# Side work of a two-layer transformer kernel placed unit by unit, with a four-instruction rotation

### Which function is being tuned?

```python
for i in range(DEPTH):                       # 2 layers
    u = rms_norm(h, ln_mix_pre[i])
    m = nsa_mixer(u, ...) if i == 0 else mla_mixer(u, ...)
    h = h + rms_norm(m, ln_mix_post[i])
    u = rms_norm(h, ln_ffn_pre[i])
    h = h + rms_norm(swiglu(u, ...), ln_ffn_post[i])

# nsa: 16 heads of 64; the first 16 columns of q, ks, kw are rotated
#   o = gate0 * softmax(q kc) vc + gate1 * softmax(q ks) vs + gate2 * softmax(q kw) vw
# mla: 16 heads, 64 plain and 32 rotated columns
#   q = rms_norm(q_lat) w_q_up; k, v = rms_norm(kv_lat) w_kv_up; o = softmax(q k) v
# rope: [x1 cos - x2 sin, x2 cos + x1 sin]
```

### What does the change do?

1. **Placement.** The rules of `attend` on ScalarE and VectorE and `splits_0` to `splits_3` are replaced by `attend_nsa` and `attend_mla`, in which every unit's work is written out. On TensorE the fills follow tables keyed by unit and place (0, 1, 2 for the first, second, third fill), in place of rules. In NSA's turn 0 the compressed branch's three steps go to units 2, 4 and 7 in place of 3, 5 and 6.
2. **Rotation.** `rotate` calls a new `rope_heads`: two multiplications over both halves of the view at once, then a subtraction and an addition. It reads tables of cos and sin laid out for two query blocks, four heads and both halves. GpSimd writes them once with eight copies (four of 128x64, four of 128x128), behind the gains, and VectorE waits for them before its first rotation.
3. **Links.** In `rope`, which still does the keys' rotations, the first three multiplications and the subtraction no longer link.
4. `taken` in NSA gets a wait for the previous `out_sum`, since it can now come later relative to it.

The number of splits, products and copies stays the same.

```diff
             x1, x2 = view[..., 0:half], view[..., half:2 * half]
-            tally.link(dve.tensor_tensor(tmp(0), x1, c, ALU.mult))
-            tally.link(dve.tensor_tensor(tmp(1), x2, s, ALU.mult))
-            tally.link(dve.tensor_tensor(tmp(2), x2, c, ALU.mult))
+            dve.tensor_tensor(tmp(0), x1, c, ALU.mult)
+            dve.tensor_tensor(tmp(1), x2, s, ALU.mult)
+            dve.tensor_tensor(tmp(2), x2, c, ALU.mult)
             tally.link(dve.tensor_tensor(tmp(3), x1, s, ALU.mult))
-            tally.link(dve.tensor_tensor(x1, tmp(0), tmp(1), ALU.subtract))
+            dve.tensor_tensor(x1, tmp(0), tmp(1), ALU.subtract)
             ins = dve.tensor_tensor(x2, tmp(2), tmp(3), ALU.add)
...
+        def rope_heads(tally, m, view, last_sem=None):
+            dve = tally.eng
+            half = view.shape[-1] // 2
+            c, s = (a[:].rearrange("p t i r k -> p t i (r k)") for a in turns_of[m])
...
+            dve.tensor_tensor(by_cos, view, c, ALU.mult)
+            tally.link(dve.tensor_tensor(by_sin, view, s, ALU.mult))
+            dve.tensor_tensor(view[..., 0:half], by_cos[..., 0:half], by_sin[..., half:], ALU.subtract)
+            ins = dve.tensor_tensor(view[..., half:], by_cos[..., half:], by_sin[..., 0:half], ALU.add)
...
+            pool.wait_ge(sem("tables"), 2)
+            for m, step in (("nsa", 2), ("mla", 1)):
+                for to, tab in zip(turns_of[m], (cos, sin)):
+                    for t in range(T):
+                        src = tab[:, t, 0:16:step].unsqueeze(1).unsqueeze(1).to_broadcast([P, QUAD, 2, 16 // step])
+                        pool.tensor_copy(to[:, t], src).then_inc(sem("turn_tables"), 1)
...
-                        if n == 3:
+                        if n == (2, 3, 3, 3)[turn]:
                             cmp_scores(turn)
-                        if n == 5:
+                        if n == (4, 5, 5, 5)[turn]:
                             cmp_turn(turn)
-                        if n == 6:
+                        if n == (7, 6, 6, 6)[turn]:
                             cmp_values(turn)
...
             def up_fill(turn):
+                parts = ({(1, 1): (0,), (1, 2): (1,), (2, 0): (2, 3), (3, 1): (4,), (3, 2): (5,), (6, 2): (6,), (7, 1): (7,)},
+                         {(1, 0): (0, 1, 2), (1, 2): (3,), (4, 1): (4,), (4, 2): (5,), (6, 0): (6,), (6, 2): (7,)})[turn]
...
+            def attend_nsa():          # ScalarE
...
+                probs("nsa", 9)
+                queries_out("nsa", 2, 0, turned_at(1))
+                split_hi(act, NSA_OUT, SLOT, part=0)
+                exps("nsa", 11)
...
+                probs("nsa", 13)
+                cmp_probs(1)
+                q_out("nsa", 3, NSA_Q1 + 8)
+                exps("nsa", 15)
...
+            def attend_mla():          # ScalarE
...
+                keys_out(1, 0, turned_at(2))
+                split_hi(act, MLA_UP1 + 6, widths[0])
+                exps("mla", 4)
...
+                exps("mla", 7)
+                split_hi(act, MLA_UP1 + 7, widths[1])
...
+                keys_out(3, 2, turned_at(6))
+                split_hi(act, MLA_OUT + 2, SLOT, part=0)
+                split_hi(act, MLA_OUT + 2, SLOT, part=1)
+                exps("mla", 24)
...
+                exps("mla", 28)
+                piece_hi(act, 2, 1)
...
+            def attend_nsa():          # VectorE
...
+                masked("nsa", 8)
+                split_lo(dve, NSA_Q1 + 6, 3 * KVW)
+
+                masked("nsa", 9)
+                q_low(2)
+                out_cmp(0, 0)
+                out_sum(0, 0)
...
+                masked("nsa", 13)
+                cmp_masked(1)
+                split_lo(dve, NSA_OUT, SLOT, part=0)
...
+                masked("nsa", 16)
+                out_cmp(1, 0)
+                out_sum(1, 0)
+                q_low(3)
...
+            def attend_mla():          # VectorE
...
+                masked("mla", 17)
+                rotate("mla", 3)
+                taken("mla", 1, 0)
...
+                masked("mla", 27)
+                split_lo(dve, MLA_OUT + 2, SLOT, part=1)
...
```

More of the change, by code:

```diff
@@ L133, in trunk @@
         rope_tmp = sb("rope_tmp", [P, 4, 128])
+        turns_of = {m: [sb(f"{name}_{m}", [P, T, QUAD, 2, half]) for name in ("cos", "sin")]
+                    for m, half in (("nsa", 8), ("mla", 16))}
         eps = sb("eps", [P, 1])
@@ L1180, in q_fill @@
             def q_fill(turn):
+                parts = ({(0, 0): (0, 1), (1, 1): (1, 2), (1, 2): (2, 3), (2, 0): (3, 5), (2, 1): (5, 6), (3, 0): (6, 7), (3, 1): (7, 9), (4, 1): (9, 11), (4, 2): (11, 13), (5, 1): (13, 15), (6, 2): (15, 16)},
+                         {(1, 0): (0, 1), (1, 1): (1, 2), (2, 0): (2, 5), (2, 2): (5, 7), (3, 2): (7, 10), (4, 0): (10, 11), (4, 1): (11, 13), (5, 1): (13, 14), (5, 2): (14, 16)})[turn]
                 def fill(n, at_):
[L1183 to L1189, removed]
+                    if (n, at_) in parts:
+                        first, end = parts[n, at_]
+                        if first == 0:
+                            pe.wait_ge(sem("nsa_q_out"), (turn + 2) * 2 * T)
+                        q_part(NSA_Q1 + 3 * turn + 3, range(first, end))
                 return fill
@@ L1216, in fill @@
                         turn_piece(pe, s, 0)
-                    if turn == TURNS - 1 and step == 2 and at_ == 0:
+                    if turn == TURNS - 1 and (step, at_) == turned[1]:
                         pe.wait_ge(sem(f"{m}_out"), T * (TURNS - 2) + 2)
@@ L1226, in fill @@
                         wait_lo(pe, s, 1)
[L1227 to L1234, removed]
+                    for half, k in parts.get((step, at_), ()):
+                        if k % 4 == 0:
+                            take(pe, out_tile(n, half, k))
+                        if k == 0:
+                            wait_lo(pe, s, 0)
+                        out_product(n, s, 0, k, half)
                 return fill
@@ new lines, in cmp_exp, with probs, cmp_probs @@
+            def cmp_exp(turn):
+                act.wait_ge(sem("cmp_masked"), turn + 1)
+                act.activation(c4, c4, ACT.Exp, scale=-1.0).then_inc(sem("cmp_exp"), 1)
+            def probs(m, unit):
+                n = unit % UNITS
+                width = (2 if m == "nsa" else 1) * (n // QUAD + 1) * P
+                act.wait_ge(sem(f"{m}_turned"), unit + 1)
+                copy(probs_at[m][unit % 3][:, 0:width], bank[2 + n % 2][:, 0:width]).then_inc(sem(f"{m}_probsT"), 1)
+            def cmp_probs(turn):
+                act.wait_ge(sem("cmp_turned"), turn + 1)
+                copy(cT[0:CROWS, :], bank[5][0:CROWS, 2 * P:4 * P]).then_inc(sem("cmp_probsT"), 1)
@@ L1684, in _ @@
+            attend_nsa()
             output_norm_ffn(0, NSA_OUT, FFN0)
@@ L1803, in output_norm_ffn @@
                 taken(m, TURNS - 1, 1)
-                out_cmp(m, TURNS - 1, 1)
-                out_sum(m, TURNS - 1, 1)
+                if m == "nsa":
+                    out_cmp(TURNS - 1, 1)
+                    out_sum(TURNS - 1, 1)
                 piece_lo(dve, s, 3)
@@ L1910, in taken @@
                     return
+                if turn * T + t > 0:
+                    dve.wait_ge(sem("nsa_out"), 1 + turn * T + t)
                 f = fac[:, t, :, 1:3].rearrange("p i b -> p b i").unsqueeze(3).to_broadcast([P, 2, QUAD, HD])
@@ L1914, in taken, with out_cmp @@
                     .then_inc(sem("nsa_taken"), 1)
-            def out_cmp(m, turn, t):
-                if m == "mla":
-                    return
+            def out_cmp(turn, t):
                 dve.wait_ge(sem("cmp_values"), turn + 1)
@@ L1921, in out_cmp, with out_sum @@
                                   ALU.mult).then_inc(sem("cmp_taken"), 1)
-            def out_sum(m, turn, t):
-                if m == "mla":
-                    return
+            def out_sum(turn, t):
                 dve.wait_ge(sem("nsa_taken"), turn * T + t + 1)
```

532 lines of the change are left out of this document (346 added, 186 removed).

### Where does the old version spend its time?

One profiled execution on the slowest core, in us unless ns is written; L12 is line 12 of the kernel. 1 busy time (PEld: TensorE's weight loads), 2 busy tenths in 40 slices (PEclk: granted clock), 3 DMA queues, 4 the chain that ended last, 5 costly groups with the idle time before them and its releaser, 6 DMA issues.

```text
span 714.0 us, 10075 instructions
## 1 busy us (share of the span) xinstructions
PE 680.2 (95%) x3568; PEld 578.4 (81%) x3568; DVE 421.6 (59%) x882; ACT 403.4 (56%) x797; POOL 10.3 (1%) x32
## 2 busy tenths in 40 slices
PE   7999889899999999999998999997999999999996
PEld 6888888888778888888887988886878888888885
DVE  5786756687665455444468675454674444445555
ACT  6787767686564433333376577675663334444443
POOL 4000000000000000000000000000000000000000
PEclk9999999899999999999999999998999999999999
DMA  8944314124345555555543443533136454545531
GB/s 301 314 129 114 95 37 154 59 76 148 117 137 184 198 197 195 195 197 187 196 153 96 133 142 111 177 118 118 60 117 236 176 176 176 176 176 176 176 117 60
DMA packets 54481, 108.94 MB, mean 153 GB/s; under 512 B 2272, under 2 KB 16656, under 8 KB 54448
## 3 DMA queue, kind: packets, MB, share of 16 engines
q1 hardware_dynamic: 53536, 105.73, 44.0%
q0 software_dynamic: 912, 2.78, 1.2%
HBM read 107.46 MB, written 1.05 MB: 152 GB/s over the span
## 4 chain that ended last, share of the span: by engine, by line
PE 76%; DVE 10%; ACT 10%; issue 3%; DMA 1%; DVEq 0%; SPq 0%; ACTq 0%
PE bank L328 22%; PE bank L330 21%; PE bank L329 21%; PE bank L943 3%; DVE w_lo L320 2%; ACT act_hi L536 2%; ACT w_hi L311 2%; ACT s_sb L1440 1%; PE bank L921 1%; PE bank L996 1%; PE bank L805 1%; PE bank L1047 1%; DMA raw<-in_nsa_w_in 1%; ACT s_sb L392 1%; PE bank L866 1%
## 5 line engine op out<-in xcount | busy, mean ns | idle before, releaser
L320 DVE TENSOR_TENSOR w_lo<-raw,w_hi 128x2048 fp32r<-128x2048 f32 (+6 forms) x111 | 206.7, 1877 | 63.7 <-ACT w_hi L311 63.4
L328 PE MATMUL bank<-w_hi,act_lo 128*128 128x512 f32 (+4 forms) x504 | 193.7, 384 | 3.5 <-DVE w_lo L320 1.6
L330 PE MATMUL bank<-w_hi,act_hi 128*128 128x512 f32 (+4 forms) x504 | 188.8, 375 | 0.0
L329 PE MATMUL bank<-w_lo,act_hi 128*128 128x512 f32 (+4 forms) x504 | 188.5, 374 | 0.0
L311 ACT ACTIVATE w_hi<-raw 128x2048 fp32r<-128x2048 f32 (+6 forms) x112 | 174.3, 1576 | 9.4 <-PE bank L330 8.4
L328 PEld LDWEIGHTS bank<-w_hi,act_lo 128*128 128x128 f32 x504 | 95.4, 189 | 21.1 <-DVE w_lo L320 2.3
L330 PEld LDWEIGHTS bank<-w_hi,act_hi 128*128 128x128 f32 x504 | 95.1, 189 | 16.8
L329 PEld LDWEIGHTS bank<-w_lo,act_hi 128*128 128x128 f32 x504 | 95.4, 189 | 15.4
L1375 ACT ACTIVATE hidT_hi<-bank 128x512 fp32r<-128x512 f32 x20 | 11.9, 597 | 164.1 <-PE bank L805 164.1
L1822 DVE TENSOR_TENSOR hidT_lo<-bank,hidT_hi 128x512 fp32r<-128x512 f32 x20 | 13.8, 691 | 130.2 <-ACT hidT_hi L1375 130.2
L328 PE MATMUL bank<-w_hi,hidT_lo 128*128 128x512 f32 x160 | 63.3, 396 | 0.0
(11 more groups left out here) (243 smaller groups left out, 965.4 us busy)
## 6 DMA issues: line engine op xcount, KB each, us to landing
raw<-in_w_gate_up SPq DMA_DIRECT2D x44, 1024.0 KB, 5.3
raw<-in_w_down SPq DMA_DIRECT2D x22, 1024.0 KB, 4.9
raw<-in_nsa_w_in SPq DMA_DIRECT2D x5, 1024.0 KB, 7.5
raw<-in_w_q_up SPq DMA_DIRECT2D x8, 576.0 KB, 4.1
raw<-in_nsa_w_out SPq DMA_DIRECT2D x4, 1024.0 KB, 5.0
raw<-in_mla_w_out SPq DMA_DIRECT2D x4, 1024.0 KB, 5.0
raw<-in_mla_w_in SPq DMA_DIRECT2D x4, 768.0 KB, 4.5
raw<-in_nsa_w_in SPq DMA_DIRECT2D x6, 384.0 KB, 3.4
```

Source lines behind the costliest of these rows:

```text
L320: ins = dve.tensor_tensor(lo[:, cols], raw[s][:, cols], hi[:, cols].bitcast(F32), ALU.subtract)
L328: pe.matmul(dst, a_lo, b_hi, start=start, stop=False)
L329: pe.matmul(dst, a_hi, b_lo, start=False, stop=False)
L330: return pe.matmul(dst, a_hi, b_hi, start=False, stop=stop)
```

### What were the times without the change?

| | |
|---|---|
| three runs | 715.04, 712.62, 711.57 us; median 712.62 |
| profiled execution | span 714.0 us, mean granted TensorE clock 0.984; no separate time of it is given, so its span stands for it |
| TensorE (PE) busy | 680.2 us, 95% |
| VectorE (DVE) busy | 421.6 us, 59% |
| ScalarE (ACT) busy | 403.4 us, 56% |
| POOL busy | 10.3 us, 1% |
| NSA attention | 84 to 168 us: PE busy 76.21 of 84, granted clock 0.94 |
| MLA attention | 430 to 500 us: PE busy 62.74 of 70, granted clock 0.93 |

### What was expected?

TensorE was taken as bound in feed-forward, with gains only in and just ahead of attention: waits -9.8, clock -3.4, new waits +1.6, together -11.6 from span 714.0, giving 702.4, forecast 701 us; range 693.5 to 711.5.

### Did it help?

The kernel now needs 2.9% less time.

| | before | changed |
|---|---|---|
| median | 713.83 us (four executions, 711.57 to 716.91) | 693.4 us (693.03, 693.43, 693.57) |
| ratio | | 0.9711, 95% interval 0.9681 to 0.9741 |
| profiled execution | span 714.0 | 693.57, span 691.8 |
| mean granted clock | 0.984 | 0.994 |
| TensorE busy | 680.2 | 669.9 |

A fourth execution of the changed kernel took 1342.79 us at the full granted clock; it is left out of the median, and what held it up isn't known.

A forecast was written before the change was run, and what follows sets the result against it.

The forecast's parts named there:

- Clock, -3.4 forecast: Low-clock stretches at 120 to 136 and 484 to 501 us cost 3.4 each; one was counted as regained.
- Waits that go: TensorE's waits in and just ahead of both attention stages shrink, rotations and ropes included: 9.8 us in all.
- rotate(3): MLA: standing behind masked(17), it makes queries at the turn's start wait some 0.65 us, leaving 0.4 gained.
- The low end of the range: 693.5 us: some 2.5 under the 696 rival, if the waits of 1.71, 2.61 and 3.98 go entirely.
- New waits: Allowance of 1.6 us for all waits that surface when others shrink.
- the output weights' load: NSA: ScalarE reaches the weights' first half before exps(11), about 1.6 us sooner; cost between 0 and 1.6.
- q_out(3) ahead of exps(15): NSA turn 1 to 2: four copies, 1.6 us overlapped, of which 0.7 was expected to be seen.
- Rotation: Each saves 0.6 us where TensorE waits: 0.61 before 101.48, 0.5 before 420.58; keys' ropes ahead of attention 0.3.
- The waits only move: Rival: in attention ScalarE is as late as VectorE was, so only 1.5 us is gained, 711; chance 0.18.
- The clock comes back whole: Rival: both low-clock stretches in attention reach 1.00 and no new wait comes, 696; chance 0.18.
- GpSimd's copies: Rival: copies at about 42 to 46 us slow VectorE's part_lo by at most 2.4 us, 703.4; chance 0.05.
- Slower, ScalarE's bound: Rival: 21 splits moved ahead of exps outgrow ScalarE's 15.4 us idle time, adding 6.6: 717.5; chance 0.07.

The follow-up runs named there:

- e9: Changed kernel with three extra linked 256-element VectorE multiplications ahead of masked(10) in NSA: 697.12 us (693.75 to 698.03).
- e4: Changed kernel with the old rotation of six linked instructions and all rope links back, no tables or GpSimd copies: 698.91 us.
- e3: Changed kernel with both attention orders put back, keeping the new rotation, tables and missing links: 710.02 us, ratio 0.9955 to the kernel before.
- e14: Changed kernel with the rotation in six unlinked instructions, no tables and no GpSimd copies: 694.92 us.
- e6: Changed kernel with only ScalarE's order put back in both attentions: 703.79 us.
- e5: Changed kernel with only VectorE's order of side work put back in both attentions: 699.76 us.
- e15: The changed kernel itself, unaltered, run again in five executions on one chip: 693.97 us (693.45 to 694.50).
- e16: Changed kernel with NSA's second piece_lo ahead of a split and cmp_masked in unit 28, five executions on one chip: 692.13 us.
- e8: Changed kernel with NSA's second piece_lo moved ahead of a split and cmp_masked in unit 28: 692.37 us (691.42 to 693.70).
- e2: Changed kernel with MLA attention's order of all three engines put back: 700.71 us (698.82 to 701.36).
- e11: Changed kernel with nine extra linked 256-element VectorE multiplications ahead of masked(10) in NSA: 699.34 us.

### Why was the prediction short?

- **Clock, -3.4 forecast, -8.5 measured: the step that failed most.** "Of the two stretches at 3.4 I take one back" went wrong twice. The earlier trace rows held two of four low stretches; the page's line of clock tenths rounds the two shorter ones away, and I hadn't laid windows over the whole stage. And there was no reason to leave one standing once the waits ahead of it went: in the changed kernel each stretch whose waits went is at 1.00. The 27 stretches of the eighteen traces show the link between wait and clock, and the executions of e9 that it isn't a certain one. What decides in which execution it falls stays open, and with it how much of the 8.5 the next execution would show.
- **Waits that go, -9.8 forecast, -13.4 measured.** I kept back an eighth to a third of most groups for a remainder. There was next to none: all of 4.32 went, 6.67 of 7.00, and the 1.7 of the earlier trace rows, against 0.67 for rotate(3), foretold as 0.65. I left out two waits of before, though both could be read in the trace: 0.85 for q_low at 83.35, which went, and 1.24 for piece_lo, which stayed as 1.10. Waits under 0.2 and one of 0.65 give the other 0.4. The low end of the range took 2.5 for such remainders, which add up to 2.1, and nothing for waits overlooked.
- **New waits, +1.6 forecast, about +1.6 measured, elsewhere.** New or longer are 0.63 for piece_lo, 0.47 for exps in the last turn and 0.45 more at the start of NSA attention. Where I had looked there was none: ScalarE stood 0.59 us for the output weights' load at 104.45, but the exps behind it weren't late for anyone, and q_out(3) ahead of exps(15), priced at 0.7, showed no wait either. That the size fits is luck.
- **Rotation, -1.4 with the ropes, by e4 5.5 in the new order and by e3 2.9 in the old.** The lengths were right to 0.04 us and the link's 0.11 as well, and the ropes gave 0.17 where 0.3 was taken. "Each rotation saves 0.6, but only where TensorE waits for it" holds, but it was counted in two places of four (101.48 and 420.58): the wait at 83.35 stood behind a rotation too, and in the new order so does MLA's unit 16. And it was priced without the clock, which in e4 is the larger part, 3.4 of 5.9. By the rule of the Trainium skill (page "VectorE: DVE Perf Modes", section "The DRAIN you can't avoid") a semaphore between two instructions costs nothing extra; rows and runs disagree for these short ones: 0.21 against 0.32 us from start to start, and 4.0 us by e4 less e14.
- **The rest.** These terms leave 1.8 us of the 22.2 without an account, all of it in TensorE's busy time; it stays open.
- **The rivals.** "The waits only move" is out: their sum fell by 12. "The clock comes back whole" was nearest, by its mechanism as well, except that new waits came. GpSimd's copies: no cost (VectorE's durations beside them are the same, and part_lo's wait goes with the ropes' links). The rule of the Trainium skill (page "GPSIMD Engine Reference", section "Key points") was hardly put to the test, since the copies were over by 43.41 and most of VectorE's work beside them reads one operand, from a bank; the one split of two operands that they touch, for its last half microsecond, took 2.29 us with and without them. "Slower, ScalarE's bound" (its sum gives 717.7, not 717.5): e6 shows the reverse of it.
- **Whose wait it is.** I read most of the earlier trace rows as VectorE's lateness, and ScalarE's half only at 485.08. e5 and e6 (6.3 and 10.4) say that ScalarE's order matters no less, since VectorE's splits wait for ScalarE's halves; because each includes a misfit with the other's new order, they don't rank the two.

### What carries over to other kernels?

Price a wait of the bounding engine with the clock that follows it: here about half of the waits of 1 us or more had a stretch at the 1.2 GHz level behind them that cost another 1.7 to 3.4 us, and taking away 12 us of waits came with 22 between the profiled spans. Lay windows of a few us over the whole stage before summing up, and where the wait names one engine, look at what that engine had waited for. A link between instructions that don't use each other's result can go, and that is worth most right in front of the bounding engine.

### What did the runs show of the hardware?

- Two VectorE multiplications of 128 elements without a semaphore between them start 0.20 to 0.21 us apart, linked 0.32 to 0.33 (the ropes of the changed kernel and of e4). Neither form changes their own 0.28 to 0.29. Of 64 elements: 0.14 apart (e14), linked 0.26 (e4).
- The clock behind a wait falls in some executions and not in others. The same program ran at mean granted clocks from 0.990 to 0.999 (e9), 4.3 us apart; the kernel before from 0.978 to 0.992, 715.6 to 709.4 us (nine executions beside e15). Of 54 waits of 1 us or more in the eighteen traces 26 had a fall behind them. Whether fewer waits make a kernel steadier is open: e16's five executions lie within 0.54 us, but four of the same kernel in e8 within 2.3.
- A low stretch with work in it cost 1.7 us (fifteen of them in the traces of e3 to e14), 3.4, or once, in e2, 5.1, and a longer wait didn't buy a longer one: 1.7 behind 1.10 us in the changed kernel and behind 3.33 us in e11.
- GpSimd's eight copies took 2.2 us together, 41.25 to 43.41, where 2.4 had been worked out.
